# Retention: a head's output projection is placed after the next head's projections

### Which function is being tuned?

```python
def retention_chunkwise(q, k, v, s0):
    ...
    def step(s, qkv):
        qc, kc, vc = qkv
        scores = jnp.einsum('bhcd,bhed->bhce', qc, kc) * dmask
        o = (jnp.einsum('bhce,bhev->bhcv', scores, vc)
             + jnp.einsum('bhcd,bhdv->bhcv', qc * q_dec, s))
        s = s * chunk_dec + jnp.einsum('bhcd,bhcv->bhdv', kc * k_dec, vc)
        return s, o
    ...

def retention_mixer(x, pos, s0, w_in, gn_g, w_out):
    B, T, _ = x.shape
    proj = x @ w_in
    q, k, v, g = jnp.split(proj, [RET_QK, 2 * RET_QK, 2 * RET_QK + RET_VDIM], axis=-1)
    ...
    q = rotary(heads(q, RET_DK), pos)
    k = rotary(heads(k, RET_DK), pos) * (RET_DK ** -0.5)
    v = heads(v, RET_DV)
    o, s = retention_chunkwise(q, k, v, s0.astype(jnp.float32))
    mu = jnp.mean(o, -1, keepdims=True)
    var = jnp.mean(jnp.square(o - mu), -1, keepdims=True)
    o = ((o - mu) * lax.rsqrt(var + GN_EPS)).transpose(0, 2, 1, 3).reshape(B, T, RET_VDIM) * gn_g
    y = (jax.nn.silu(g.astype(jnp.float32)) * o).astype(x.dtype) @ w_out
    return y, s
```

### What does the change do?

The output projection of head h - 1 is emitted after the projections of head h, in the program and in the weights' order; that of the last head follows directly. Before a thread projects head h it waits for its prompt chunk of head h - 1, and before the output projection of h - 1 for that head's sample strand too. The sample strand of head h starts when that of h - 1 has ended. The gates, and the sample group's q, k, v and gates, are held twice. The normalised heads, which had a buffer of their own, are written over kT (the first two blocks of 128 tokens) and over kd (the other two, once the matmuls of the state update have been issued). regB is 832 bytes larger per partition, regC 1,888 bytes smaller.

```diff
@@ -46,8 +46,8 @@
 NSS = 5
 NSB = 3
 REG_A = 25600
-REG_B = 27200
-REG_C = 26880
+REG_B = 28032
+REG_C = 24992
 
 ENGS = ["sync", "act", "dve", "pool", "pe"]
 
@@ -516,8 +516,11 @@
         items.extend((f"{nm}out{l}", j, 2048) for j in range(11))
 
     ffn("f1", 0)
-    for h in range(HEADS):
-        items.extend(("ret", h * 8 + j, 2048) for j in range(8))
+    for h in range(HEADS + 1):
+        if h < HEADS:
+            items.extend(("ret", h * 8 + j, 2048) for j in range(6))
+        if h > 0:
+            items.extend(("ret", (h - 1) * 8 + j, 2048) for j in range(6, 8))
     ffn("f2", 0)
     ffn("f1", 1)
     for hf in range(2):
@@ -1178,7 +1181,7 @@
                 if half == 1:
                     for it in its:
                         PS.put(it)
-                yield tt("pool", dst[:, half, :], t1, t2, op, (fb,), (db,))
+                yield tt("pool", dst[:, half, :], t1, t2, op, (fb,), (db[half] if isinstance(db, list) else db,))
             FP.put(fp)
             ev.on = True
 
@@ -1204,7 +1207,7 @@
             it = yield PS
             p16 = it[0][:].bitcast(BF16)
             yield tr([(p16[:, c * 256 + f * 128:c * 256 + (f + 1) * 128], kT[:, f, c * 128:(c + 1) * 128], ident_t[:])
-                      for c in range(4) for f in range(2)], it[1], (R["kT"][1],))
+                      for c in range(4) for f in range(2)], it[1], R["kT"][1])
             for c in range(4):
                 yield act(kd[:, c, :], p16[:, c * 256:(c + 1) * 256], AF.Identity, (it[1], ctab_b), (R["kd"][1][c],),
                           scale=CT("kdec", h * 4 + c, h * 4 + c + 1))
@@ -1216,7 +1219,7 @@
                 n = CN - 128 * j
                 it = yield PS
                 yield mm(it[0][:, 0:n], it[1], [(kT[:, f, j * 128:(j + 1) * 128], qT[:, f, j * 128:CN]) for f in range(2)],
-                         (R["kT"][1], R["qT"][1]))
+                         R["kT"][1] + [R["qT"][1]])
                 yield stt("dve", sT[:, so:so + n], it[0][:, 0:n], CT("ksc", h * 4 + j, h * 4 + j + 1), CT("tri", 0, n), MUL, MUL,
                           (it[1], ctab_b), (R["sT"][1][j],))
                 PS.put(it)
@@ -1249,6 +1252,7 @@
                 else:
                     yield stt("dve", s, s, CD[h], it[0][:, :], MUL, ADD, (it[1], s32_b[h][f]), (s32_b[h][f],))
                 PS.put(it)
+            R["kdfree"].on = True
             s_seq[h] = g * 2 + ci + 1
             if g == NG - 1 and ci == 1:
                 for f in range(2):
@@ -1261,8 +1265,8 @@
                     trb = (t0, t1)
                 for a in range(2):
                     q16 = trb[a][0][:].bitcast(BF16)
-                    yield tr([(q16[:, b * 512 + i * 128:b * 512 + (i + 1) * 128], on[:, i, (a * 2 + b) * 128:(a * 2 + b + 1) * 128],
-                               ident_t[:]) for b in range(2)], trb[a][1], (R["on"][1][i],))
+                    yield tr([(q16[:, b * 512 + i * 128:b * 512 + (i + 1) * 128], on[i][:, (a * 2 + b) * 128:(a * 2 + b + 1) * 128],
+                               ident_t[:]) for b in range(2)], trb[a][1], R["on"][1][i])
             for vc in range(4):
                 yield ev["g"][vc]
                 q16 = trb[vc // 2][0][:].bitcast(BF16)
@@ -1282,12 +1286,16 @@
             yield from rstd(gs, gb[i0 // 2], i0, 2, CT("geps", h * 4 + i0, h * 4 + i0 + 2), 128)
             for i in (i0, i0 + 1):
                 it = R["o"][i]
-                yield act(on[:, i, :], it[0][:, :], AF.Identity, (it[1], gb[i0 // 2]), (R["on"][1][i],),
+                if i >= 2:
+                    yield R["kdfree"]
+                yield act(on[i], it[0][:, :], AF.Identity, (it[1], gb[i0 // 2]), R["on"][1][i],
                           bias=gs[:, i, 9:10], scale=gs[:, i, 8:9])
                 PS.put(it)
                 R["onev"][i].on = True
 
-        def ret_samp(th, g, h, R, C, ev, done):
+        def ret_samp(th, g, h, R, C, ev, done, before):
+            if before is not None:
+                yield before
             qS, kS, kdS, vS, sgS, sTS, onS = (R[n][0] for n in ("qS", "kS", "kdS", "vS", "sgS", "sTS", "onS"))
             gs, gb = R["gs"][0], R["gs"][1][2]
             yield ev["kS"]
@@ -1363,27 +1371,54 @@
             def new(nm, shape, dt=BF16, nb=None):
                 R[nm] = (r.alloc(shape, dt), r.buf(f"{nm}{ci}") if nb is None else [r.buf(f"{nm}{ci}_{i}") for i in range(nb)])
             new("qT", [2, CN])
-            new("kT", [2, CN])
+            new("kT", [2, CN], nb=2)
             new("kd", [4, 256], nb=4)
             new("v", [4, DV], nb=4)
-            new("sg", [4, CN], nb=4)
+            SGS = []
+            for i in range(2):
+                SGS.append((r.alloc([4, CN], BF16), [r.buf(f"sg{ci}_{i}_{k}") for k in range(4)]))
             new("sT", [1280], nb=4)
-            new("on", [4, DV], nb=4)
+            kTt, kdt = R["kT"], R["kd"]
+            kdv = kdt[0].rearrange("p (a b) c -> p a (b c)", a=2)
+            R["on"] = ([kTt[0][:, 0, :], kTt[0][:, 1, :], kdv[:, 0, :], kdv[:, 1, :]],
+                       [[kTt[1][0]], [kTt[1][1]], kdt[1][0:2], kdt[1][2:4]])
             new("sbf", [2, DV])
             new("gs", [5, 16], F32, nb=3)
             if th.samp:
-                new("qS", [2, SCOL])
-                new("kS", [2, SCOL])
                 new("kdS", [256])
-                new("vS", [DV])
-                new("sgS", [4, SCOL])
                 new("sTS", [32])
                 new("onS", [DV])
+                R2 = []
+                for i in range(2):
+                    R2.append({nm: (r.alloc(shape, BF16), r.buf(f"{nm}{i}"))
+                               for nm, shape in (("qS", [2, SCOL]), ("kS", [2, SCOL]), ("vS", [DV]), ("sgS", [4, SCOL]))})
             R["o"] = [None] * 4
             xs = [xb_t[:, kc, c0:c0 + CN] for kc in range(KC)]
             xS = [xb_t[:, kc, PG:T] for kc in range(KC)]
-            zc = None
+            zc, zcS, after = begin_ln(th, idx, False, g, HEADS)
+            on = Ev()
+            on.on = True
+            ends = []
+
+            def project_out(h):
+                done, doneS, sg, sgS = ends[h]
+                yield done
+                if th.samp:
+                    yield doneS
+                yield from out_pass(th, 4, lambda k: (sg[0][:, k, :], sg[1][k], on),
+                                    (lambda k: (sgS[0][:, k, :], sgS[1], on)) if th.samp else None, False, zc, zcS)
+            base = R
             for h in range(HEADS):
+                if h >= 1:
+                    yield ends[h - 1][0]
+                R = dict(base)
+                R["sg"] = SGS[h % 2]
+                R["o"] = [None] * 4
+                R["kdfree"] = Ev()
+                if th.samp:
+                    if h >= 2:
+                        yield ends[h - 2][1]
+                    R.update(R2[h % 2])
                 ev = {k: Ev() for k in ("q", "k", "qS", "kS", "vS", "gS")}
                 ev["v"] = [Ev() for _ in range(4)]
                 ev["g"] = [Ev() for _ in range(4)]
@@ -1408,7 +1443,7 @@
                     th.pos += 1
                 sc.spawn(ret_chunk(th, g, h, R, ev, done), -2)
                 if th.samp:
-                    sc.spawn(ret_samp(th, g, h, R, C, ev, doneS), 2.5)
+                    sc.spawn(ret_samp(th, g, h, R, C, ev, doneS, ends[h - 1][1] if h else None), 2.5)
                 w0, wb0 = yield from getw(th)
                 i1 = th.pos + 1
                 if ci == 1:
@@ -1444,15 +1479,10 @@
                                                AF.Silu, ev["gS"]), -1)
                     if vc % 2:
                         th.pos += 1
-                yield done
-                if th.samp:
-                    yield doneS
-                if h == 0:
-                    zc, zcS, after = begin_ln(th, idx, False, g, HEADS)
-                on = Ev()
-                on.on = True
-                yield from out_pass(th, 4, lambda k: (R["sg"][0][:, k, :], R["sg"][1][k], on),
-                                    (lambda k: (R["sgS"][0][:, k, :], R["sgS"][1], on)) if th.samp else None, False, zc, zcS)
+                ends.append((done, doneS, R["sg"], R["sgS"] if th.samp else None))
+                if h >= 1:
+                    yield from project_out(h - 1)
+            yield from project_out(HEADS - 1)
             after()
 
 
```

### Where does the old version spend its time?

One profiled execution on the slowest core, in us unless ns is written; L12 is line 12 of the kernel. 1 busy time (PEld: TensorE's weight loads), 2 busy tenths in 40 slices (PEclk: granted clock), 3 DMA queues, 4 the chain that ended last, 5 costly groups with the idle time before them and its releaser, 6 DMA issues.

```text
span 3545.7 us, 54546 instructions; the slowest of 8 cores (3535.3 to 3545.7 us)
## 1 busy us (share of the span) xinstructions
PE 3130.7 (88%) x19104; PEld 1470.1 (41%) x19104; DVE 1459.3 (41%) x2637; ACT 1076.9 (30%) x1829; POOL 708.9 (20%) x916
## 2 busy tenths in 40 slices
PE   5999789778999987799989998888799999768996
PEld 2444334334444443344444443333344444323443
DVE  2217444543141158731231275445411521877213
ACT  1114332342131147421231143334311311673112
POOL 1012122220120124400210222223102102233011
PEclk9999898779999998899999998888899999988998
DMA  7442344544434423334464424444344344231441
GB/s 154 72 72 49 115 98 90 131 106 72 72 54 78 72 40 58 62 50 74 92 155 72 78 42 133 128 123 116 71 72 72 60 72 66 47 58 33 73 72 55
DMA packets 106955, 284.59 MB, mean 80 GB/s; under 512 B 16320, under 2 KB 16960, under 8 KB 106432
## 3 DMA queue, kind: packets, MB, share of 16 engines
q0 software_dynamic: 53280, 191.13, 32.0%
q1 hardware_dynamic: 53408, 89.98, 7.7%
HBM read 427.51 MB, written 44.65 MB: 133 GB/s over the span
## 4 chain that ended last, share of the span: by engine, by line
PE 80%; DVE 5%; issue 5%; DMA 4%; ACT 4%; SPq 0%; POOL 0%; DVEq 0%; ACTq 0%; POOLq 0%
PE ps L716 80%; DMA s_regC<-sret 2%; DVE s_xa L751 2%; DMA s_xa<-xT 1%; ACT s_regC L745 1%; ACT s_fp L745 1%; DMA ret_s<-s_regC 1%; ACT s_xb L745 1%; DVE s_regC L756 1%; ACT L745 1%; PE ps L726 1%; ACT s_regB L745 1%; DVE s_fp L1551 0%; SPq L156 0%; DVE s_regB L756 0%
## 5 line engine op out<-in xcount | busy, mean ns | idle before, releaser
L716 PE MATMUL ps<-s_xb,s_wb 128*128 128x512 bf16 (+1 forms) x10944 | 1739.3, 317 | 166.0 <-ACT s_xb L745 90.4
L716 PEld LDWEIGHTS ps<-s_xb,s_wb 128*128 128x128 bf16 x10944 | 820.1, 98 | 1072.8 <-issue 243.8
L156 POOL DMA_DIRECT2D s_wb<-wts x370 | 202.9, 548 | 1974.6 <-PE ps L716 1820.8
L745 ACT ACTIVATE s_sa<-ps 128x512 bf16<-128x512 f32 (+2 forms) x376 | 219.0, 583 | 1005.7 <-PE ps L716 1005.5
L716 PE MATMUL ps<-s_regB,s_wb 128*128 128x32 bf16 (+1 forms) x3856 | 510.0, 283 | 7.8 <-ACT s_fp L745 4.6
L716 PE MATMUL ps<-s_regA,s_wb 128*128 128x512 bf16 x1928 | 448.9, 381 | 44.0 <-DVE s_regA L751 38.9
L716 PEld LDWEIGHTS ps<-s_regB,s_wb 128*128 128x128 bf16 x3856 | 251.4, 98 | 270.1 <-issue 38.5
L751 DVE TENSOR_TENSOR s_regB<-ps,s_sa 128x512 bf16<-128x512 f32 (+2 forms) x200 | 131.4, 657 | 547.5 <-PE ps L716 526.9
L751 DVE TENSOR_TENSOR s_regA<-ps,s_sa 128x512 bf16<-128x512 f32 x176 | 121.7, 692 | 456.4 <-PE ps L716 449.1
L745 ACT ACTIVATE s_zq<-s_xa 128x512 bf16<-128x512 f32 x192 | 121.1, 631 | 591.8 <-DVE s_xa L756 478.0
L716 PEld LDWEIGHTS ps<-s_regA,s_wb 128*128 128x128 bf16 x1928 | 180.9, 98 | 250.4 <-issue 53.3
(11 more groups left out here) (115 smaller groups left out, 2139.6 us busy)
## 6 DMA issues: line engine op xcount, KB each, us to landing
s_wb<-wts POOLq DMA_DIRECT2D x354, 512.0 KB, 5.3
s_regC<-sret SPq DMA_DIRECT2D x128, 256.0 KB, 3.8
ret_s<-s_regC SPq DMA_DIRECT2D x128, 256.0 KB, 2.5
s_xa<-xT SPq DMA_DIRECT2D x32, 256.0 KB, 9.6
yT<-s_regA SPq DMA_DIRECT2D x16, 256.0 KB, 3.8
yT<-s_regB SPq DMA_DIRECT2D x16, 256.0 KB, 2.2
s_wb<-wts POOLq DMA_DIRECT2D x8, 416.0 KB, 5.0
s_regC<-rot SPq DMA_DIRECT2D x2, 1056.0 KB, 22.8
```

The lines of the kernel that those rows point to most:

```text
L156: self.prog[eng].append(("o", lambda e, o=out, i=in_: e.dma_start(out=o, in_=i), d.h, 16))
L716: ins = e.matmul(out, l, r, start=(start and i == 0), stop=(stop and i == n - 1))
L745: return e.activation(out=out, in_=in_, func=func, **kw)
```

### How fast was the old version?

| | before |
|---|---|
| median of 3 runs (us) | 3546.13 (3545.93 to 3552.31) |
| the profiled execution: its time, its span (us) | 3547.24, 3545.7 |
| TensorE busy (us, share of the span) | 3130.7, 88% |
| VectorE, ScalarE, GpSimd busy (us) | 1459.3, 1076.9, 708.9 |
| chain that ended last: TensorE, load of sample states, store of sample states | 80%, 2%, 1% |
| granted clock, mean of a core | 0.925 to 0.927 |

### What did the forecast say?

It took the cores as bound by TensorE, starved once per head. A gain of about 10 us, with about 100 us doubted and a slower case of 3576 us, led to 3536 us, range 3466 to 3566 us.

### Did it help?

The edit hardly moved the run time (-0.4%).

| | before | after |
|---|---|---|
| median of 6 runs (us) | 3549.0 | 3537.96 |
| ratio after to before, 95% interval | | 0.996 (0.9948 to 0.9971) |
| span of the slowest core, profiled execution (us) | 3545.7 | 3536.7 |
| mean clock of a core | 0.925 to 0.927 | 0.928 to 0.932 |

One execution of each kernel was disturbed (3990.62 and 4075.86 us), as were some of the later ones; the ratios and the times given for the experiments leave these out, the medians of this table do not. By the ratio the change gives about 14 us (0.004 of 3549.0); these two medians differ by 11 us.

The account below looks back on a forecast made before the run.

Parts of the forecast that it names:

- The same burst should come one head later, still alone: On TensorE in retention: build-time order and lowest sample priority keep the states' burst, moved one head later, not under projections.
- both threads still block at the same distance, eight ring items: Both threads block eight ring items ahead, as before: two an output projection, six a head's projections.
- The gain from the set-up and a few units in gaps: Sample head's set-up and few units slipped into TensorE gaps: 1 to 2 us for each of eight heads, about 10 us.
- 17 us less: If states flowed under the projections, each shrinking starved TensorE stretch loses some 17 us, about 100 us in all; doubted.
- a burst of the second group as 24 us: One starved TensorE stretch, from 2260 to 2284, lasts about 24 us, with single waits of 4.21 and 3.85 us.
- the count of six: Six of eight starved TensorE stretches, three per group, would shrink if the sample states flowed under the projections.
- The way to a slower time: Last two sample heads back to back; one burst per group loses cover, about 15 us each: 3576 us; slower 0.26.
- the late output projection itself gains little: The predicted gain named only a sample head's set-up and units in gaps, with no term for the late output projection.

### Why was the prediction right?

The main cause of the result: the order of the work is fixed when the program is built, and it puts the sample strands last. So although the changed program lets the states flow under the next head's projections, most of them don't: each head's states still come in a burst with both threads blocked, one head later. What the change gained, about 14 us, comes from the set-up of a sample head (the keys' transposes, the scores and what VectorE and ScalarE make of them). It now runs ahead of the burst, by some 70 us at the second head of a group, and so the burst begins ahead of the other thread's last chunk matmuls and overlaps them; at the third head of the first group its first states run among the threads' projections.

Two numbers show it. With that set-up alone made early in the old kernel (there with the matmul of the values), the time came to 0.9956 of the old one, where the change itself gives 0.996. With only the sample strands' priority raised in the changed kernel, it took 3395.07 us, 143 us less than without. The priority ranks the strands for PSUM tiles and on the other engines as well as on TensorE; which of these counts most was not separated.

- "The same burst should come one head later, still alone": right in the main. After the change TensorE waited 38.4 us for casts of states in the first group (51.0 before), in bursts 36 to 62 us long on core 5, and in the second group the 50 us stretches around them had 35 to 36 us of matmuls at a clock of 0.69 to 0.73. With the priority raised the wait was 0.3 us. Not quite alone: at a group's third head, whose bursts are the longest (62 and 49 us), some states run among the threads' matmuls.
- That both threads still block at the same distance, eight ring items: the bursts agree with it; the length of the ring itself was not varied.
- The gain from the set-up and a few units in gaps, "1 to 2 us for each of eight heads: about 10 us": the mechanism was right, and the term was mis-sized and wrongly spread. The first group's retention stage became 14.6 us shorter, some 3.7 us a head; the second's 0.2 us. In the first group of the old kernel the first state matmuls stood behind the other thread's chunk (506.88, after 16 matmuls at 503.33). In the second they stood ahead of it already, so moving the set-up won nothing there. I had read my rows in the second group, and carried them over to the first. That the sum came out near is luck: more than twice the price, at half the heads, gives 14.8 us where 10 were forecast (3536 forecast, 3537.96 measured).
- What it would be worth if the states did flow, "17 us less" in each of six bursts, about 100 us: mis-sized. With the priority raised they did flow, and the two stages lost 75.2 and 65.2 us against the changed kernel (467.3 to 392.1, 467.9 to 402.7), 140 us in all. On core 5 the idle time from a head's first state matmul to its tail fell from 13.9 to 17.1 us down to 0.7 to 3.1 us in six bursts, but only from 17.9 and 16.5 to 13.1 and 12.5 us in the last burst of each group. So the count of six was about right and the price of one too low; how the 140 us divide among the heads was not measured. The forecast had also counted a burst of the second group as 24 us, from 2260 on, where its first state matmul stands at 2249.44, beside the other thread's chunk. Of the 75.2 us, 54.0 are idle time (81.8 to 27.8); the rest, 21.2, goes with the clock, since the time at 1.2 GHz fell from 133.1 to 27.3 us.
- The way to a slower time, a burst that loses its cover at a group's end: it did not come. On core 5 the last two bursts of a group idle 34.1 us after the change (16.2 and 17.9) and 37.7 before in the first group; 33.6 and 33.4 in the second.
- That the late output projection itself gains little: nothing speaks against it. With it kept but the samples awaited at their own head, the kernel took 1.002 times the old time; there the second thread's late projection comes behind the burst, so what it could fill in that thread was not tried by itself.

The Trainium skill, "Perfetto Trace Analysis", section "Optimization Strategy", says that a gap which repeats on the engine that should be full can mean too little SBUF or PSUM for the next tile. Here it was something else: with the same five state buffers and eight PSUM banks, the waits for casts of states in the first group went from 38.4 us to 0.3 us by priority alone. The same section of the Trainium skill says that where the most-contended engine changes over time, interleaving the regimes may help. TensorE stays the busiest here, but the DMA share was 0.65 in a burst and 0.33 between bursts; the run with raised priority, which mixed the two, took 143 us less and agrees.

### What carries over to other kernels?

Where a program merges strands into fixed queues, a freed dependence brings little until the scheduler's order uses it: the new order alone gave about 14 us, the raised priority alone 101, and both together 154. Look in the trace for work that is ready and stands behind strands of higher priority (here 46 us in the old kernel, from the sample values' projection to the keys' transposes, and 43 us in the new one, from the values' copy to the matmul that reads it), and change order and priority together. Price a mechanism in each stage that repeats it; the same code gave 14.6 us in one pass and 0.2 in the other, because its neighbours stood otherwise.

### What did the runs show of the hardware?

If the states' transfers had set the pace, state loads that land among weight loads should have landed late. They hardly did: the median from issue to landing of a 256 KB state load was 3.8 us in the changed kernel, where they come in bursts, and 4.0 us with the priority raised, where they are spread among the projections. That of a 512 KB weight load, over the whole program, was 5.3 us in both; the first group's stage moved 126 GB/s in place of 106 on core 5. From the profile pages of the changed kernel and of the run with raised priority:

```profile
s_wb<-wts POOLq DMA_DIRECT2D x354, 512.0 KB, 5.3
s_regC<-sret SPq DMA_DIRECT2D x128, 256.0 KB, 3.8
```

```profile
s_wb<-wts POOLq DMA_DIRECT2D x354, 512.0 KB, 5.3
s_regC<-sret SPq DMA_DIRECT2D x128, 256.0 KB, 4.0
```
